# The feed-forward network of 16 sample rows, moved into the first group of prompt rows

### What is the reference?

```python
def swiglu(h, w_up, w_down):
    g, u = jnp.split(h @ w_up, 2, axis=-1)
    return (jax.nn.silu(g) * u) @ w_down
...
        fp = swiglu(yp * (1.0 + scp) + shp, w_up[l], w_down[l])
        fs = swiglu(ys * (1.0 + scs) + shs, w_up[l], w_down[l])
        yp = layer_norm(DEEPNORM_ALPHA * yp + (1.0 + gtp) * fp, ln2_w[l], ln2_b[l])
        ys = layer_norm(DEEPNORM_ALPHA * ys + (1.0 + gts) * fs, ln2_w[l], ln2_b[l])
```

### What does the change do?

The ninth group is no longer called. The first prompt group is called with `ride=True`: it prepares the 16 sample rows at its start (`h2Ts`), and in each of its 22 chunks, behind the prompt's operations, runs the sample rows' 16 matmuls on the chunk's weights, into two alternating parts of the PSUM buffer `pT` (which is one key for the dependencies), with the sigmoid and the products of their own. Behind the group's four output tiles come the sample rows' 44 down matmuls, their layer norm and their store. Four small SBUF buffers are new.

```diff
--- before.py
+++ after.py
@@ -938,8 +938,16 @@
 
             wcount = [0]
 
-            def ffn_group(gi, ntok, tiles, sample=False):
+            yos = sb2("yos", [NB, D]); h2Ts = sb2("h2Ts", [128, 8, NB], BF16); hidTs = sb2("hidTs", [128, 22, NB], BF16); sgts = sb2("sgts", [128, 2, NB])
+
+            def ffn_group(gi, ntok, tiles, sample=False, ride=False):
                 hs = gi % 2
+                if ride:
+                    P.op('pe', [lambda e, kc=kc: e.transpose(out=pT[:, kc * NB:(kc + 1) * NB], in_=y1s[:, kc * 128:(kc + 1) * 128], identity=idf[0:NB, 0:NB]) for kc in range(8)],
+                         reads=['y1s', 'idf'], writes=['pT'])
+                    P.op('dve', lambda e: e.tensor_tensor(out=tm2[:, 0:128].rearrange("p (a b) -> p a b", a=8), in0=pT[:, 0:128].rearrange("p (a b) -> p a b", a=8), in1=sc2[:, :, 1:17], op=ALU.mult),
+                         reads=['pT', 'sc2'], writes=['tm2'])
+                    P.op('dve', lambda e: e.tensor_tensor(out=h2Ts[:], in0=tm2[:, 0:128].rearrange("p (a b) -> p a b", a=8), in1=mT2[:, 0:8, 1:17], op=ALU.add), reads=['tm2', 'mT2'], writes=['h2Ts'])
                 if not sample:
                     g0 = tiles[0] * 128
                     P.dma('sp', [(xT2[hs][:, kc, :], y1b[g0:g0 + 512, kc * 128:(kc + 1) * 128]) for kc in range(8)],
@@ -973,6 +981,17 @@
                     P.op('dve', lambda e, bi=bi: e.tensor_tensor(out=sgt[bi][:, 0:ntok], in0=pG[bi][:, 0:ntok], in1=sgt[bi][:, 0:ntok], op=ALU.mult), reads=[('pG', bi), ('sgt', bi)], writes=[('sgt', bi)])
                     P.op('dve', lambda e, bi=bi, c=c: e.tensor_tensor(out=hidT[hs][:, c, 0:ntok], in0=pU[bi][:, 0:ntok], in1=sgt[bi][:, 0:ntok], op=ALU.mult),
                          reads=[('pU', bi), ('sgt', bi)], writes=[('hidT', hs, c)])
+                    if ride:
+                        o = (c % 2) * 2 * NB
+                        P.op('pe', [lambda e, kc=kc, w=w, o=o: e.matmul(pT[:, o:o + NB], lhsT=wring[w][:, kc, 0:128], rhs=h2Ts[:, kc, :], start=(kc == 0), stop=(kc == 7)) for kc in range(8)] +
+                                   [lambda e, kc=kc, w=w, o=o: e.matmul(pT[:, o + NB:o + 2 * NB], lhsT=wring[w][:, kc, 128:256], rhs=h2Ts[:, kc, :], start=(kc == 0), stop=(kc == 7)) for kc in range(8)],
+                             reads=[('wring', w), 'h2Ts'], writes=['pT'])
+                        sv_ = sgts[:, bi, :]
+                        P.op('act', lambda e, o=o, sv_=sv_: e.activation(out=sv_, in_=pT[:, o:o + NB], func=AF.Exp, scale=-1.0), reads=['pT'], writes=[('sgts', bi)])
+                        P.op('act', lambda e, sv_=sv_: e.activation(out=sv_, in_=sv_, func=AF.Ln, bias=1.0, scale=1.0), reads=[('sgts', bi)], writes=[('sgts', bi)])
+                        P.op('act', lambda e, sv_=sv_: e.activation(out=sv_, in_=sv_, func=AF.Exp, scale=-1.0), reads=[('sgts', bi)], writes=[('sgts', bi)])
+                        P.op('dve', lambda e, o=o, sv_=sv_: e.tensor_tensor(out=sv_, in0=pT[:, o:o + NB], in1=sv_, op=ALU.mult), reads=['pT', ('sgts', bi)], writes=[('sgts', bi)])
+                        P.op('dve', lambda e, o=o, sv_=sv_, c=c: e.tensor_tensor(out=hidTs[:, c, :], in0=pT[:, o + NB:o + 2 * NB], in1=sv_, op=ALU.mult), reads=['pT', ('sgts', bi)], writes=[('hidTs', c)])
                 ntl = 1 if sample else 4
                 for j in range(ntl):
                     mp = NB if sample else 128
@@ -995,11 +1014,18 @@
                         P.op('dve', lambda e: e.scalar_tensor_tensor(out=rr2[0:NB, :], in0=y1s[:], scalar=ALPHA, in1=tm2[0:NB, :], op0=ALU.mult, op1=ALU.add), reads=['y1s', 'tm2'], writes=['rr2'])
                         ln2_tail(rr2[0:NB, :], st5, yo[0][0:NB, :], ['rr2'], ('yo', 0), npart=NB)
                         P.dma('sp', (ys, yo[0][0:NB, :]), reads=[('yo', 0)], semkey='yo0', final=True)
+                if ride:
+                    for nn in range(2):
+                        P.op('pe', [lambda e, c=c, nn=nn: e.matmul(pZ[nn][0:NB, :], lhsT=hidTs[:, c, :], rhs=wdn[:, c, nn * 512:(nn + 1) * 512], start=(c == 0), stop=(c == 21)) for c in range(22)],
+                             reads=[('hidTs', c) for c in range(22)] + ['wdn'], writes=[('pZ', nn)])
+                        P.op('dve', lambda e, nn=nn: e.tensor_tensor(out=tm2[0:NB, nn * 512:(nn + 1) * 512], in0=pZ[nn][0:NB, :], in1=g2s[:, nn * 512:(nn + 1) * 512], op=ALU.mult),
+                             reads=[('pZ', nn), 'g2s'], writes=['tm2'])
+                    P.op('dve', lambda e: e.scalar_tensor_tensor(out=rr2[0:NB, :], in0=y1s[:], scalar=ALPHA, in1=tm2[0:NB, :], op0=ALU.mult, op1=ALU.add), reads=['y1s', 'tm2'], writes=['rr2'])
+                    ln2_tail(rr2[0:NB, :], st5, yos[:], ['rr2'], 'yos', npart=NB)
+                    P.dma('sp', (ys, yos[:]), reads=['yos'], semkey='yos', final=True)
 
             for gi in range(DBG['ng2']):
-                ffn_group(gi, 512, [gi * 4 + j for j in range(4)])
-            if SAMPLE:
-                ffn_group(NT // 4, NB, None, sample=True)
+                ffn_group(gi, 512, [gi * 4 + j for j in range(4)], ride=(SAMPLE and gi == 0))
 
         P.emit()
     return nc
```

### What does the profiler show before the change?

One profiled execution on the slowest core, in us unless ns is written; L12 is line 12 of the kernel. 1 busy time (PEld: TensorE's weight loads), 2 busy tenths in 40 slices (PEclk: granted clock), 3 DMA queues, 4 the chain that ended last, 5 costly groups with the idle time before them and its releaser, 6 DMA issues.

```text
span 2104.8 us, 30824 instructions; the slowest of 8 cores (2089.0 to 2104.8 us)
## 1 busy us (share of the span) xinstructions
PE 1659.9 (79%) x8819; PEld 805.3 (38%) x8968; DVE 1149.5 (55%) x2503; ACT 1051.4 (50%) x2122; POOL 82.0 (4%) x106
## 2 busy tenths in 40 slices
PE   0247888888888888274358999999999999999973
PEld 0123444434444343053323444444444444444432
DVE  0036999999999998342123443444535454535342
ACT  0025777777777776310134454453536454545432
POOL 3000010201100000011000000000000000000000
PEclk9978999999999999675568999999999999999985
DMA  9991349799897252298865445453536353544424
GB/s 160 151 140 40 101 96 151 101 146 149 151 146 124 75 127 66 69 179 134 157 147 153 133 152 141 128 168 110 177 94 190 101 174 117 160 130 132 159 82 160
DMA packets 230758, 277.35 MB, mean 132 GB/s; under 512 B 130000, under 2 KB 178432, under 8 KB 230048
## 3 DMA queue, kind: packets, MB, share of 16 engines
q1 hardware_dynamic: 148912, 220.84, 37.2%
q0 software_dynamic: 81680, 54.53, 24.9%
HBM read 274.83 MB, written 68.62 MB: 163 GB/s over the span
## 4 chain that ended last, share of the span: by engine, by line
PE 56%; DVE 12%; issue 11%; DMA 8%; ACT 7%; SPq 4%; another core or an unknown queue 1%; DVEq 0%; ACTq 0%; POOL 0%; POOLq 0%
PE pZ L980 15%; PE pS L966 13%; PE pO L968 6%; PE pK L968 6%; DMA s_xt<-wam 4%; PE pZ L712 3%; PE pZ L713 3%; PE pT L583 2%; SPq L116 2%; PE pZ L583 2%; SPq L119 2%; DMA s_wring<-wus 1%; PE pK L655 1%; DVE s_st L692 1%
## 5 line engine op out<-in xcount | busy, mean ns | idle before, releaser
L966 PE MATMUL pS<-s_h2T,s_wring 128*128 128x512 bf16 (+1 forms) x1556 | 342.4, 360 | 60.7 <-DMA s_wring<-wus 22.4
L980 PE MATMUL pZ<-s_win,s_hidT 128*128 128x512 bf16 (+1 forms) x1424 | 316.8, 382 | 5.2 <-DVE s_hidT L974 3.5
L973 DVE TENSOR_TENSOR s_sgt<-pS,s_sgt 128x512 f32<-128x512 f32 (+1 forms) x198 | 125.3, 633 | 336.6 <-ACT s_sgt L972 335.6
L583 PE MATMUL pZ<-s_win,s_hT 128*128 128x512 bf16 x993 | 241.4, 387 | 55.1 <-ACT s_st L697 30.6
L970 ACT ACTIVATE s_sgt<-pS 128x512 f32<-128x512 f32 (+1 forms) x198 | 108.6, 549 | 273.3 <-PE pS L966 263.5
L966 PEld LDWEIGHTS pS<-s_h2T,s_wring 128*128 128x128 bf16 x1584 | 144.0, 99 | 232.3 <-issue 71.8
L980 PEld LDWEIGHTS pZ<-s_win,s_hidT 128*128 128x128 bf16 (+1 forms) x1452 | 142.3, 98 | 178.1 <-issue 9.1
L968 PE MATMUL pO<-s_h2T,s_wring 128*128 128x512 bf16 (+1 forms) x777 | 171.3, 360 | 1.8 <-DVE s_sgt L973 0.9
L968 PE MATMUL pK<-s_h2T,s_wring 128*128 128x512 bf16 (+1 forms) x778 | 169.1, 356 | 0.7
L583 PEld LDWEIGHTS pZ<-s_win,s_hT 128*128 128x128 bf16 x1024 | 96.1, 99 | 181.8 <-issue 86.6
L972 ACT ACTIVATE s_sgt<-s_sgt 128x512 f32<-128x512 f32 (+1 forms) x198 | 115.4, 583 | 17.8 <-ACT s_sgt L971 0.7
(11 more groups left out here) (301 smaller groups left out, 2384.1 us busy)
## 6 DMA issues: line engine op xcount, KB each, us to landing
s_wring<-wus SPq DMA_DIRECT2D x198, 512.0 KB, 3.6
s_tab<-tabs SPq DMA_DIRECT2D x32, 512.0 KB, 7.9
s_xt<-xp SPq DMA_DIRECT2D x32, 512.0 KB, 6.3
y1d<-s_y SPq DMA_DIRECT2D x32, 512.0 KB, 7.0
s_yB<-y1d SPq DMA_DIRECT2D x32, 512.0 KB, 4.8
yp<-s_yo SPq DMA_DIRECT2D x32, 512.0 KB, 5.1
wus<-w_up POOLq DMA_DIRECT2D x44, 256.0 KB, 44.8
xbd<-xp POOLq DMA_DIRECT2D x8, 1024.0 KB, 29.8
```

What stands on the lines that cost most here:

```text
L583: P.op('pe', [lambda e, kc=kc, pz=pz, n0=n0, nw=nw: e.matmul(pz[:, 0:nw], lhsT=hT[s2][:, kc, :], rhs=win[:, kc, n0:n0 + nw], start=(kc == ...
L966: P.op('pe', [lambda e, kc=kc, w=w, bi=bi: e.matmul(pG[bi][:, 0:ntok], lhsT=wring[w][:, kc, 0:128], rhs=h2T[hs][:, kc, 0:ntok], start=(kc ...
L973: P.op('dve', lambda e, bi=bi: e.tensor_tensor(out=sgt[bi][:, 0:ntok], in0=pG[bi][:, 0:ntok], in1=sgt[bi][:, 0:ntok], op=ALU.mult), reads= ...
L980: P.op('pe', [lambda e, c=c, nn=nn, j=j, mp=mp: e.matmul(pZ[nn][0:mp, :], lhsT=hidT[hs][:, c, j * 128:j * 128 + mp], rhs=wdn[:, c, nn * 51 ...
```

### What were the times without the change?

| | |
|---|---|
| time, median of 3 runs | 2266.43 us (2099.33 to 2279.99) |
| time of the profiled execution | 2106.39 us |
| span of its slowest core / of the fastest | 2104.8 / 2089.0 us |
| TensorE matmul busy | 1659.9 us (79%) |
| VectorE busy | 1149.5 us (55%) |
| ScalarE busy | 1051.4 us (50%) |
| weight chunks (`wring`) | 198 loads of 512 KB, 3.6 us to landing |
| share of TensorE in the chain that ended last | 56% |

### What happened to the run time?

The kernel now needs 1.9% less time.

The changed kernel takes 2065.73 us (median of 9 executions, 2062.76 to 2094.78) and the kernel before 2108.68 us (median of 10, 2099.33 to 2279.99). The ratio is 0.9813, with a 95% interval of 0.9796 to 0.983, so 1.7 to 2.0% less time, about 39 us. In some executions of either kernel one die was granted a lower clock (the profiled one of after took 2094.78 us, and its core 1 ran at 0.81 from 1920 to 2080 us), so the ratio leaves those out.

What follows compares the result with a forecast made beforehand. TensorE was taken to bound the prompt groups, and half-clock small matmuls, a ScalarE/VectorE chain and weight loads the sample group at the end. 2104.8 - 50 (end) + 23 (first group) = 2078 us, range 2058 to 2102.

Steps and rivals of the forecast that it cites:

- what goes: At the kernel's end: the sample group behind the last prompt matmul goes, about 50 us off the 2104.8 us span.
- what comes: In the first prompt group, on TensorE: 23 us added, 13 us over 22 chunks and 10 us of down matmuls.
- Step 1: End of the span: last prompt matmul ends at 2035.5 us, its store lands near 2054.7, so about 50 us go.
- Step 2: Sample group at the end: its 11.5 MB of weight loads ran inside that end, so dropping them brings nothing beyond it.
- Step 3: First prompt group, on TensorE: the sample rows' matmuls add 23 us; small ScalarE and VectorE operations fit into idle time.
- 0.6 us per chunk: First prompt group: sixteen 16-column matmuls with a wait or two take 0.6 us per chunk, 13 us for 22 chunks.
- 10 us for the 44 down matmuls: First prompt group: the sample rows' 44 down matmuls, 11.61 us at clock 0.84, take 10 us at full clock.
- The rival: First prompt group: single buffer `pT` bares the chain each chunk, 63 us added, about 2118 us; unlikely (0.04 for over 2% slower).

### Why was the forecast right, and which terms were off?

The forecast was 2078 us, a gain of 1.2% (27 us), and within 2% as the likeliest outcome. Measured were 2065.73 us and a ratio of 0.9813 (0.9796 to 0.983), a gain of 39 us. The direction, the range and the account of what goes and what comes held. Two terms were off, both to the same side: 3 us in what goes and 9 us in what comes.

**Main cause of the outcome.** The 16 sample rows no longer make a pass of their own through the feed-forward network. That pass cost 53 us: without the sample network the kernel takes 0.9749 of the time before. Folded into the first prompt group it costs 13 us. The time behind the last prompt matmul fell from 69.4 to 16.3 us, which is -53, and the stretch from the first to the last prompt matmul grew from 941.9 to 954.6 us, which is +13. That gives -40, beside the 39 us measured.

**Step 1, the tail: right, 3 us too small.** The forecast took 50 us off. It let the last output tile leave 14.1 us behind the last prompt matmul and its store land 5.1 us later, 19 us in all. The store it read, at 2049.56 us in the kernel before, is that of the tile before the last, held up behind the sample group's weight loads; the last tile's was issued at 2052.17 us, held up likewise, though the tile was ready 13.0 us behind the matmul. With the sample group gone from the end, the last store is issued 13.0 us behind the matmul and the span ends 3.2 us later: 16.3 us. So the row was misread, and the term came out near by luck.

**Step 2, the weight loads that go bring nothing beyond the tail: right as a sum, but it leaves open what they cost inside it.** With the sample group left at the end but without its loads, it still cost 39 us. So 14 to 15 of the 53 us were waits for chunks. The rest was the wait for its prepared input (5.7 us), the chain of small operations over 22 chunks (23.5 us) and the down matmuls (12.6 us, of which some 3 are lower clock).

**Step 3, 23 us added in the first group: the term that was mis-sized; it is about 14.** Its parts (the up part of a group is its 22 chunks, the down part its matmuls with the resident weights):
- 0.6 us per chunk for sixteen 16-column matmuls. The rows gave 0.36 us as the busy time of eight, but the next eight start before that time is over. From start to start eight take 0.20 us, so a chunk takes 0.41 us more (3.86 in place of 3.45) and 22 chunks take 9.0 us, not 13.
- 10 us for the 44 down matmuls: they took 9.66 us.
- No term for what comes back. In the second group, where the scheduler put the down matmuls, they stood where TensorE had waited for VectorE (1.44 and 1.57 us): its up part, with the 9.66 us in it, grew by 6.2 us only, from 79.6 to 85.8. In the first group the up part grew by 7.8 us, not 9.0: 97.8 us as the mean of 8 cores, against 90.0 over the 32 cores of the four kernels that order that group as before (86.8 to 94.9). Part of that 1.2 us may be scatter, since stretches at half clock fall differently from core to core. 7.8 + 6.2 = 14.0 us. Set against one profiled execution alone the sum moves: from the first to the last prompt matmul the changed kernel took 13 us more than the kernel before and 17 us more than the one without the sample network.

Folding into the sixth prompt group cost 26 us, so that 14 us was hit is in part luck. The matmuls were the same, but new waits came (4.0 us for weight chunks, 1.7 us for the single buffer `pT`) where there had been none, and nothing was given back. There the sample matmuls also started 10 to 16 us behind the prompt matmuls of their chunk and not 3.5, and so held the ring buffers longer; the place and that order were not tried apart.

**The rival, slower because `pT` makes TensorE wait each chunk: did not happen, and is real.** In the changed kernel TensorE waited for `pT` once in the first group, 4.20 us, at a place where the kernel before waited 3.57 us as well. About 3.45 us of prompt matmuls lie between two sets and cover the chain. When the sample rows got weight loads of their own, the sets came in pairs, the chain stood bare (2.23 us per pair, 13.5 us in all on one core), and together with later waits for VectorE the kernel lost 28 of the 39 us.

**Is it the place or the sharing?** The place at the end alone was not the cost. With its own loads and its own pass the sample group was slower in front (ratio 1.0044, first prompt matmul 59 us later) and in the middle (1.0038) than at the end. Most of the gain came from both together: sample matmuls between prompt matmuls, on chunks that are already there. Between prompt matmuls but on loads of their own, 11 of the 39 us were left.

The Trainium skill, page "TensorE: Matmul & The Clock Gate", section "Wait — 56ns, not 53.3ns?", says that matmuls never start less than about 25 ns apart, however few columns they have. The trace agrees: 0.20 us for eight at 16 columns is 25 ns each. By that figure the 352 small matmuls would be 8.8 us, as an estimate; the trace has 9.0.

### What carries over to other kernels?

- A small batch that needs the same streamed weights as a large one should not have a pass of its own: here that pass cost 53 to 62 us at the end, in the middle or in front, and 13 or 26 us as a rider between the large batch's matmuls.
- Price short matmuls by the distance from start to start, not by their busy time (0.20 against 0.36 us for eight), and look at the waits of the place where they are put: the same rider cost 13 us in one group and 26 in another, where its matmuls also ran later behind their chunk and held the weight buffers.
- A rider with a single PSUM buffer needs enough other work between two of its sets; two sets side by side expose its whole chain (2.23 us in the pair shown).
- Check which transfer a row is before an end is read from it: a queue in order can hold a finished tile's store behind other loads (ready 13.0, issued 16.7 us behind the last matmul in the kernel before, core 0).

### What did the runs show of the hardware that was not expected?

- The 16-column matmuls gain next to nothing from the clock. Eight take 0.20 us from start to start at full clock and 0.21 us in the tail at granted clock 0.50, while eight of 512 columns took 1.73 us at full clock and 3.37 at half. So what half clock cost the sample group lay in its down matmuls, which began at half clock: 12.6 us in the kernel without loads in the tail, against 9.66 at full clock in the changed one.
- Without the loads in the tail a chunk took 0.84 us. With them it took 1.7 us (37.7 us for 22, core 5), and the DMA engines were 84% busy at 263 GB/s; with the sample group in the middle they were 90% busy at 291 GB/s.
- Eight transposing loads of 128x512 held SyncE's queue of issues for 10 to 16 us, also in front of plain weight loads; with the sample group first, TensorE waited up to 11.3 us for a chunk behind them.
- Waits for weight chunks (1.5 to 4.0 us on cores 4 to 7) turned up in a group that had none, after sample matmuls had become the last readers of the ring buffers, 10 to 16 us behind the prompt matmuls of their chunk. In the first group, at 3.5 us behind, core 5 had 1.5 us of such waits, and 3.8 without sample matmuls.
